# Order of the DRAM round trips in the DMA queue of a state-space mixer: each fetch right behind its send

### What does this kernel compute?

```python
u = (h @ w_in).reshape(bsz, t_len, S5_GROUPS, S5_GROUP)        # 2048 -> 2048
bu = einsum('blgh,gph->blgp', u, bbar)                         # complex
x  = associative_scan(combine, (abar, bu))                     # over time
y  = einsum('blgp,ghp->blgh', x, c).real + d_skip * u
z  = gelu(y);  vg = z @ w_glu                                  # 2048 -> 4096
h  = h + vg[..., :D] * sigmoid(vg[..., D:])
for e in range(32):                                            # top-2 of 32, gated
    hid = silu(xt @ w_gate[e]) * (xt @ w_up[e])
    out = out + gates[:, e:e+1] * (hid @ w_down[e])
```

### What does the change do?

SyncE's instructions are put into another order. In the loop, the send and the fetch of `y` now stand together and belong to the tile before (m - 1), the send and the fetch of `u` of m + 3 stand together behind them, and the sends of `k` of m + 2 come last. Before, the order was: u send, k sends, y send, u fetch, y fetch. The waits inside the helpers are unchanged, and so are all other engines.

```diff
             u_send(0, 0)
             u_fetch(0, 0)
             u_send(1, 1)
+            u_fetch(1, 1)
             k_send(0, 0)
-            u_fetch(1, 1)
             u_send(2, 2)
+            u_fetch(2, 2)
             k_send(1, 1)
-            u_fetch(2, 2)
-
-            for m in range(KT):
-                j = m % 4
-                if m + 3 < KT:
-                    u_send(m + 3, j + 3)
-                if m + 2 < KT:
-                    k_send(m + 2, j + 2)
-                y_send(m, j)
-                if m + 3 < KT:
-                    u_fetch(m + 3, j + 3)
-                y_fetch(m, j)
+
+            def tiles(it):
+                for j in range(4):
+                    m = it * 4 + j
+                    if m >= 1:
+                        y_send(m - 1, j + 3)
+                        y_fetch(m - 1, j + 3)
+                    if m + 3 < KT:
+                        u_send(m + 3, j + 3)
+                        u_fetch(m + 3, j + 3)
+                    if m + 2 < KT:
+                        k_send(m + 2, j + 2)
+
+            for it in range(4):
+                tiles(it)
+            y_send(KT - 1, 3)
+            y_fetch(KT - 1, 3)
```

### What does the profiler show before the change?

How to read it: one execution, slowest core, us unless ns; L and a number is a source line. 1 busy time by engine, 2 the same in 40 slices (tenths; PEclk the granted TensorE clock), 3 DMA queues, 4 the chain that set the end, 5 groups by cost and what they waited for, 6 DMA issues and landing times.

```text
span 1502.3 us, 20293 instructions
## 1 busy us (share of the span) xinstructions
PE 1424.3 (95%) x8065; PEld 873.2 (58%) x8065; DVE 435.7 (29%) x819; ACT 227.8 (15%) x502; POOL 87.2 (6%) x172
## 2 busy tenths in 40 slices
PE   4899999999999999999999999999999999997995
PEld 3688888888888854544544445445445444453442
DVE  5978999110000221211211112112112111121112
ACT  4534443200000100000000000000000000000003
POOL 3123332200000000000000000000000000000000
PEclk9999999999999999999999999999999999999998
DMA  8159798558633458999999999999999999999893
GB/s 233 31 138 181 147 197 182 134 158 341 216 114 119 207 209 344 427 425 425 425 429 424 424 430 424 425 428 425 425 428 425 429 424 425 429 425 422 357 418 107
DMA packets 140743, 479.85 MB, mean 319 GB/s; under 512 B 49328, under 2 KB 104672, under 8 KB 107264
## 3 DMA queue, kind: packets, MB, share of 16 engines
q1 hardware_dynamic: 118768, 451.63, 76.6%
q10 hardware_dynamic: 17472, 17.93, 3.8%
q0 software_dynamic: 4448, 9.56, 3.4%
HBM read 471.48 MB, written 7.59 MB: 319 GB/s over the span
## 4 chain that ended last, share of the span: by engine, by line
PE 65%; DMA 27%; DVE 3%; SPq 2%; issue 1%; ACT 1%; DVEq 0%; POOLq 0%; POOL 0%; ACTq 0%
DMA arena<-in_moe_w_down 24%; PE bank L1093 19%; PE bank L1119 14%; PE bank L1006 13%; PE bank L823 7%; PE bank L1049 2%; PE bank L1064 2%; PE bank L935 2%; PE bank L895 1%; DVE arena L1226 1%; PE bank L833 1%; PE bank L1172 1%; DMA arena<-in_s_w_in 1%; PE bank L904 1%; DMA arena<-in_x 1%
## 5 line engine op out<-in xcount | busy, mean ns | idle before, releaser
L1093 PE MATMUL bank<-arena 128*64 128x512 f32 x2048 | 448.1, 595 | 10.3 <-issue 8.7
L1093 PEld LDWEIGHTS bank<-arena 128*64 128x64 f32 x2048 | 148.4, 137 | 294.7 <-issue 292.8
L1119 PE MATMUL bank<-arena 128*64 128x512 f32 x960 | 209.3, 594 | 17.2 <-DMA arena<-in_moe_w_down 17.1
L1006 PE MATMUL bank<-arena 128*128 128x256 f32 x1024 | 224.6, 380 | 0.0
L1630 DVE TENSOR_TENSOR arena<-arena,bank 128x512 f32<-128x512 f32 x120 | 82.6, 688 | 446.2 <-PE bank L1064 446.2
L1006 PEld LDWEIGHTS bank<-arena 128*128 128x128 f32 x1024 | 193.4, 190 | 25.7
L1119 PEld LDWEIGHTS bank<-arena 128*64 128x64 f32 x960 | 70.4, 137 | 145.6 <-issue 145.4
L823 PE MATMUL bank<-arena 128*128 128x272 f32 x512 | 148.3, 412 | 2.8 <-DVE arena L1346 1.6
L1049 PE MATMUL bank<-arena 128*128 128x128 f32 x1024 | 119.7, 275 | 0.0
L1049 PEld LDWEIGHTS bank<-arena 128*128 128x128 f32 x1024 | 116.9, 192 | 0.8 <-issue 0.8
L1064 PE MATMUL bank<-arena 128*128 128x256 f32 x480 | 115.9, 392 | 0.0
(11 more groups left out here) (193 smaller groups left out, 845.3 us busy)
## 6 DMA issues: line engine op xcount, KB each, us to landing
arena<-in_moe_w_gate SPq DMA_DIRECT2D x64, 2048.0 KB, 18.9
arena<-in_moe_w_up SPq DMA_DIRECT2D x64, 2048.0 KB, 23.4
arena<-in_moe_w_down SPq DMA_DIRECT2D x64, 2048.0 KB, 26.0
arena<-in_s_w_glu SPq DMA_DIRECT2D x14, 2048.0 KB, 13.4
arena<-in_s_w_in ACTq DMA_DIRECT2D x6, 2048.0 KB, 10.0
arena<-k_dram POOLq DMA_DIRECT2D x128, 64.0 KB, 4.1
arena<-in_s_w_in SPq DMA_DIRECT2D x2, 2048.0 KB, 11.5
arena<-in_s_w_glu ACTq DMA_DIRECT2D x2, 2048.0 KB, 14.3
```

The lines of the kernel that those rows point to most:

```text
L1006: last = pe.matmul(bank[2 * (j % 2) + half][:, 0:N], in_slot(s2 + half)[:, k, P * (j % 2):P * (j % 2) + P], zT[:, k, :], start=(k == 0), s ...
L1093: last = pe.matmul(bank[j % 2][SL * i:SL * i + SL, :], xg[:, KT // 2 * half + k, SL * (j % 2):SL * (j % 2) + SL], gu_slot((2 * g + i) % 8) ...
L1119: last = pe.matmul(bank[4 + c % 2][SL * i:SL * i + SL, :], hid[i][:, f, :], dn_slot(u % 8)[:, f % 2, 512 * c:512 * c + 512], start=(f == 0 ...
```

### How long did it take before?

| what | value |
|---|---|
| median of 3 runs | 1504.07 us (1501.34 to 1506.41) |
| profiled execution: own time, span | 1504.07 us, 1502.3 us |
| PE, DVE, ACT, POOL busy over the span | 95%, 29%, 15%, 6% |
| PE, DVE, ACT, POOL busy from 148 to 248 us | 99.9%, 91%, 40%, 33% |
| DMA engines' mean busy share from 148 to 248 us | 80% |
| PE idle for `u_ch` (L895 <- DMA arena<-u_dram), 95 to 295 us | 1.1 us, once |
| SyncE's queue held for u sends (L336), for y sends (L351), 95 to 295 us | 7.5 us in 6 waits, 10.9 us in 8 waits |
| first and last send of `u` | 51.58 us, 248.11 us |
| last send of `y`, first GLU load issued by SyncE | 283.67 us, 290.84 us |
| the `u` sent at 173.08 us: its first state product | 189.82 us |

### Did it help?

Slower: a run takes 3.6% more time than it did.

The changed kernel takes 1558.27 us (median of 4 runs, 1557.09 to 1561.38), beside 1505.24 us before: ratio 1.0359, 95% interval 1.0334 to 1.0386, about 53 us slower. The profiled execution has a span of 1556.8 us (before 1502.3).

The account below looks back on a forecast made before the run. TensorE paced the tile loop at 12.73 us; SyncE's queue would take over at 15.9 us. Twelve cycles give 38 us, less about 5 us slack and 3 to 6 us at the end: about +28 us, 1531 us, range 1512 to 1547.

Parts of the forecast that it names:

- which queue, and why: SyncE's in-order queue, issuing about 10.3 us per tile, would sit through both landings and become the longest cycle.
- the first step: Tile loop: SyncE's cycle grows to 15.9 us against 12.73, so twelve cycles give 38 us of lag.
- The term of `y`: In SyncE's cycle, the wait for each y send to land, put at 2.8 us.
- The term of `u`: In SyncE's cycle, the wait for each u send to land, put at 3.6 us.
- The prediction's doubt: Landings in the loop might shorten under less traffic: at 2 us each, cycle about 13.5 us, loss 5 us.
- the second step: Taken off the 38 us of lag: about 5 us of u slack and 3 to 6 us at the loop's end.
- the slack of the `u` fetch: u is first used 16.7 us after its send, the new order needs about 11.4: about 5 us slack.
- the direct fetch of the last `u`: At the end of the tile loop, fetching the last u directly gives back some 3 to 6 us.

Follow-up runs that it names:

- changed, only y waited out: Changed kernel with loop order u send, y send (m - 1), y fetch, u fetch, k sends: 1529.51 us, ratio 1.0159.
- changed, only u waited out: Changed kernel with loop order y send (m - 1), u send, u fetch, y fetch, k sends: 1529.83 us, ratio 1.0156.

### Why was the prediction wrong: the direction and the queue held, the size of the cycle did not?

The prediction said: each fetch behind its own send makes the in-order queue wait out both landings; the cycle grows from 12.73 to 15.9 us, twelve times 3.2 us are 38 us, less 5 us that the `u` fetch has in hand and 3 to 6 us given back at the end, so +28 us, 1531 us, at most 1547. The measured time is 1558.27 us, +53 us.

**The cause.** SyncE's queue became the engine that sets the pace of the tile loop, because it sits through the landing of every `u` and `y` send before it issues anything else: 99.1 us of landing waits from 88 to 345 us, against 18.4 us before, and only 5.4 us of waits for work of other engines. Its cycle is 17.7 us against 12.85 us. What shows it beyond the trace is one swap: with only the `y` fetch put behind the `u` send the landing waits fell to 34.8 us and the kernel took 1524.12 us, 34 of the 53 us less. All orders that were tried, by their landing waits:

| order of SyncE's loop | landing waits, us | cycle, us | time less before, us |
|---|---|---|---|
| before | 18.4 | 12.85 | 0 |
| old order, each y trip one tile later | 20.5 | 15.5 | +42 |
| old order, k sends at the end | 29.2 | 14.9 | +33 |
| changed, y fetch behind the u send | 34.8 | 13.65 | +19 |
| changed, only y waited out | 48.2 | 14.1 | +24 |
| changed, only u waited out | 52.2 | 14.0 | +24 |
| changed, k sends between u send and u fetch | 67.9 | 16.1 | +33 |
| changed, k sends ahead of the u pair (one run) | 81.0 | 16.9 | +44 |
| changed | 99.1 | 17.7 | +53 |

Seven of the nine rows rise together; the two whose fetches keep the old order do not, and they are taken up below.

**Right: which queue, and why.** The prediction named SyncE's queue as nearly full and then too long. It does issue for about 10.5 us in each tile, in both orders within 0.3 us, of a cycle of 12.85 us before. The loss does pass whole to the end: the first GLU load is 54.2 us later, the span 54.5 us.

**Wrong, the first step: the size of the cycle, 15.9 us for 17.7.** The prediction added 6.4 us of landings to 9.5 us of fetches and `k` sends: 3.6 us for `u` and 2.8 us for `y`, the medians to landing in the old order. In the new order a `u` send takes 4.25 us until its fetch starts (0.43 of issue and 3.8 of wait, mean of the twelve cycles) and a `y` send 3.8 us (0.4 and 3.4), 1.6 us more in all; another 0.2 us are in the issues and the gaps between them. Twelve cycles grew by 58.4 us and not by 38, so this step is worth 20 us.

The term of `y` was too small because a median was taken where a queue that sits through every landing pays the mean. The landings of `y` come in two kinds: in the loop of the kernel before, seven took 1.7 to 2.8 us and five 5.5 to 6.2 us, on average 3.7 us. In the changed kernel their average is 3.8 us. So the `y` landing hardly grew, and the old trace had its price: of the 1.6 us, 1.0 are this term and 0.6 that of `u`.

The term of `u` did grow: the first twelve `u` sends of the loop landed in 3.6 us on average before and in 4.2 us after. What goes with a long landing is traffic of the other queues. In the changed kernel GpSimd has started its eight fetches of `k` 3 to 8 us before each of the last twelve `u` sends, and 4 to 7 of them are still under way when the send is issued. With the `k` sends put back behind the `u` send that is so for two sends of twelve; the median to landing is 1.9 us, not 4.4, though the same eight `y` fetches stand right ahead. GpSimd's fetches, and the `u` send that follows them, in the changed kernel (197.46 us, 3.3 us later):

```profile
194.16 4.18 POOL L531 DMA_DIRECT2D arena<-k_dram  x8 [13.40 <-issue]
```

and with the `k` sends put back (220.02 us, 10.2 us later):

```profile
209.81 4.17 POOL L529 DMA_DIRECT2D arena<-k_dram  x8 [12.25 <-issue]
```

That these fetches are the cause was not tried by itself. The prediction's doubt had gone to the wrong side: it priced landings of 2 us under less traffic.

The Trainium skill, page "DMA: Bandwidth & Descriptors", section "Anatomy of one DMA — SWDGE (gpsimd) path", puts the fixed cost of a DMA at about 2.0 us, most of it the receipt of the last write. The lone `y` sends at the end of the loop agree within a little: 1.73 us, though from SyncE.

**Wrong, the second step: about 10 us in hand, of which 4 were to be had.** The prediction took off 5 us for the slack of the `u` fetch and 3 to 6 us for the direct fetch of the last `u`. The trip that ended last in the new order was that of `k`, whose sends had slid behind the `u` fetch. The tail, from the two traces:

| step | us |
|---|---|
| twelve cycles, 212.65 against 154.25 | +58.4 |
| first u send of the loop 91.92 against 93.86 | -1.9 |
| k sends of tile 14 stand 7.1 us behind the u send, not 2.2 | +4.9 |
| k of tile 14 used 13.3 us after its send, not 22.2 | -8.9 |
| last pass of TensorE, begun at a lower clock: 10.6 us, not 8.7 | +1.9 |
| last y product, 335.55 against 281.27 | +54.3 |

The slack there was 8.9 us, more than the 5 that were forecast, but the place of `k` took 4.9 of it back. No gain from the direct fetch of the last `u` shows at the end, since the end waited for `k`. From 58.4 to 54.3 us is 4 us, where the prediction went from 38 to 28; this step is worth 6 us.

The chain of waits of the changed kernel at that point (L361 sends `k`, L910 is the product for `y`):

```profile
313.02 0.42 SPq L361
...
322.23 2.68 DMA arena<-k_dram
...
324.96 1.98 PE bank L910 x32
...
335.55 1.05 PE bank L910 x32
```

The same 32 products take 1.98 us and, a pass later, 1.05 us: TensorE had stood idle for 4.95 us ahead of the first, and the granted clock from 300 to 345 us is 0.90, against 1.00 from 248 to 291 us before. About twice the time fits the lower of its two levels, 1.2 GHz.

**A reading that the runs refute.** TensorE waits 30.4 us for `k` in the changed loop, which looks like a fault of the late `k` sends. With the `k` sends put back right behind the `u` send these waits shrank to 1.3 us, and the kernel still took 1538.19 us, ratio 1.0218 (1.0201 to 1.0235): TensorE then waited 20.5 us for `u`. Where one queue feeds three trips, the name in the wait is only that of the trip that comes last.

**What limits the explanation.** Landing waits are not the only way in which this order can cost time. Two orders that keep the fetches apart as before were slow as well: with each `y` trip sent one tile later the kernel took 1544.75 us (landing waits 20.5 us, cycle 15.5 us), and with the `k` sends moved to the end of the old order 1535.89 us (29.2 us, 14.9 us). There the queue held 42 us for work that waited for an earlier trip of the same queue; in the changed kernel it held 5.4 us for work of any kind, so this is not what makes its 53 us. But of the 19 us left by the single swap, it is not settled how much is the 34.8 us of landing waits and how much the place of `k`; the table is read as a direction, not as a price for each microsecond. And the waits themselves can't be taken out: the Trainium skill, "DMA: Bandwidth & Descriptors", section "Two DMAs through the same engine are not ordered", says that a DMA that reads what an earlier one wrote needs the wait on the first one's semaphore, wherever both are issued. A fetch without its wait was not tried.

### What carries over to other kernels?

A wait in an in-order DMA queue costs its length times the number of trips as soon as issuing plus waits exceed the pace of the slowest engine; so put other issues between a send and the fetch that depends on it, and count the queue's cycle as issue, plus landing, plus every send. Take the mean of the landings, not their median, where the queue will sit through every one, and look at what the other queues will have under way when the send goes out. And before moving one issue, follow the ring that it closes: trip, consumer, next producer, next send; sending `y` a tile later and `k` last cost 42 and 33 us here with few landings waited out.

### What did the runs show of the hardware?

How long a send of 128 or 136 KB takes to land goes with what the other queues have under way. Three orders were looked at together: the changed one, the one with the `k` sends ahead of the `u` pair, and the one with them put back behind the `u` send. Of each, the twelve `u` sends behind the loop's first and the twelve `y` sends of the loop are sorted by two conditions at their issue: fetches of `k` (64 KB each, issued by GpSimd) still under way, and a 2 MB weight load issued by ScalarE less than 10 us before.

| at the send's issue | sends | us to landing, least, median, most |
|---|---|---|
| neither | 21 | 1.8, 1.8, 3.3 |
| k fetches under way | 32 | 1.8, 3.8, 5.0 |
| a weight load | 13 | 2.9, 5.1, 6.4 |
| both | 6 | 5.0, 7.7, 10.8 |

Of the 21, twenty took 2.2 us or less; of the 32, the two under 2.7 us had one fetch under way, the others 4 to 7.

In the changed kernel this gives the two kinds of waits for `y`. Five of the twelve in the loop were 5.2 to 6.1 us long, and those five follow a weight load issued 0.2 to 9.4 us earlier; a sixth, sent 9.2 us behind a load, waited 2.5 us, and the other six 1.4 to 3.0 us. SyncE's queue, a long wait:

```profile
242.68 0.56 SPq L345 DMA_DIRECT2D y_dram<-arena  x1
248.50 3.62 SPq L351 DMA_DIRECT2D arena<-y_dram  x8
```

And ScalarE's queue in the same stretch:

```profile
241.27 0.41 ACTq L685 DMA_DIRECT2D arena<-in_s_w_in  x1
```

That the loads or the fetches are the cause was not tried by itself.
